# Reordering the last down-projection, the last weight split and the output of a two-layer transformer kernel

## What was changed

- **First reordering.** At `f = 14` VectorE runs `compressed_probs` ahead of `lo(U_UP)` instead of behind it.
- **Second reordering.** VectorE runs `up(1)` ahead of `lo(U_UP + 4)`.
- **The last split.** The last unit's `w_lo` is made by GpSimd (`lo_whole`) instead of VectorE (the last `lo_in_loop`).
- **The last two down units** go by token tile: banks 0 and 2 get both units first, then bank 1, then bank 3 (`closing_units`). The second-last unit's low pass for banks 1 and 3 is put behind tile 0.
- **The last 128 columns** of bank 3 get their last two passes in a PSUM bank of their own (`wk[:, 0, 0:128]`), which VectorE adds to the residual and squares itself.
- **The ending per tile.** The means move to VectorE (from GpSimd and ScalarE), GpSimd keeps `pow`; ScalarE scales columns 0 to 511 of each tile, VectorE the others; five transfers (256, 256, 256, 128 and 128 KB) write the output, tile 0 first.

```diff
@@ sync
-            for b in (2, 0, 1):
-                half, tt = divmod(b, 2)
-                cols = slice(half * 512, (half + 1) * 512)
-                if b:
-                    sp.wait_ge(out_rows, tt + 1)
-                else:
-                    sp.wait_ge(out_scaled, 1)
-                sp.dma_start(out[0, tt * P:(tt + 1) * P, cols], out_s[:, tt, cols]).then_inc(out_written, 16)
-            sp.wait_ge(out_written, 64)
+            sp.wait_ge(out_scaled, 1)
+            sp.dma_start(out[0, 0:P, 0:512], out_s[:, 0, 0:512]).then_inc(out_written, 16)
+            for n, (tt, c0, c1) in enumerate(((0, 512, D), (1, 512, 768), (1, 768, D))):
+                sp.wait_ge(out_rows, n + 1)
+                sp.dma_start(out[0, tt * P:(tt + 1) * P, c0:c1], out_s[:, tt, c0:c1]).then_inc(out_written, 16)
+            sp.wait_ge(out_written, 80)
@@ scalar
-            act.wait_ge(last_part, 1)
-            act.wait_ge(sq_ready, BANKS * 6)
-            nc.scalar.activation(last_r[:, 1, 0:1], last_sums[:, 1, 1:2], ACT.Identity, bias=last_r[:, 1, 3:4]) \
-                .then_inc(last_mean, 1)
...
-            last_scale(0)
-            last_scale(3)
+            last_square(0, 0)
+            last_square(1, 2)
+            last_scale(0, gained)
+            last_square(2, 1)
+            last_square(3, 3, LAST_COLS)
+            last_scale(1, last_xg)
             act.wait_ge(out_scaled, 2)
-            act.dma_start(out[0, P:T, 512:D], out_s[:, 1, 512:D]).then_inc(out_written, 16)
+            act.dma_start(out[0, P:T, 0:512], out_s[:, 1, 0:512]).then_inc(out_written, 16)
@@ gpsimd
             lo_back(U_FFN3, 4)
             lo_whole(U_FFN3 + 1)
+            lo_whole(U_FFN3 + 3 * FI - 1)
             pool.wait_ge(last_gain_in, 16)
...
+            last_gained(0, gained)
+            last_power(0)
+            last_gained(1, last_xg)
+            pool.wait_ge(sq_ready, BANKS * 5 + 3)
+            nc.gpsimd.tensor_scalar(last_r[:, 1, 3:4], last_sums[:, 1, 0:1], EPS, None, ALU.add).then_inc(last_part, 1)
+            last_power(1)
@@ vector
+                    if half and f == 14:
+                        compressed_probs()
                     if half and f >= 14:
                         lo(U_UP + f - 14)
...
-                if f == 14:
-                    compressed_probs()
...
             lo(U_UP + 3)
+            up(1)
             lo(U_UP + 4)
-            up(1)
             up(2)
...
-                if not first:
-                    lo_in_loop(i, base, 2 if last else 3)
+                if form == "middle":
+                    lo_in_loop(i, base, 3)
...
+            last_residual(0, acc[:, 0], x_bank(0))
+            last_residual(1, acc[:, 2], x_bank(2))
+            dve.wait_ge(sq_ready, BANKS * 5 + 2)
+            nc.vector.tensor_scalar(last_r[:, 0, 0:1], last_sums[:, 0, 0:1], last_sums[:, 0, 1:2], EPS, ALU.add, ALU.add) \
+                .then_inc(last_mean, 1)
+            last_residual(2, acc[:, 1], x_bank(1))
+            dve.wait_ge(x_ready, BANKS * 4 + 2)
+            last_rows(0, 512, D)
+            last_residual(3, acc[:, 3], x_bank(3))
+            end = x_bank(3)[:, LAST_COLS:512]
+            dve.wait_ge(x_ready, BANKS * 5)
+            last_residual(4, wk[:, 0, 0:512 - LAST_COLS], end)
+            dve.wait_ge(x_ready, BANKS * 5 + 1)
+            step(nc.vector.scalar_tensor_tensor(out=work[:, 4, 0:512 - LAST_COLS], in0=end, scalar=1.0 / D, in1=end,
+                                                op0=ALU.mult, op1=ALU.mult, accum_out=last_sums[:, 1, 2:3]))
+            dve.wait_ge(last_part, 1)
+            dve.wait_ge(sq_ready, BANKS * 6)
+            nc.vector.tensor_scalar(last_r[:, 1, 0:1], last_sums[:, 1, 2:3], last_sums[:, 1, 1:2], last_r[:, 1, 3:4],
+                                    ALU.add, ALU.add).then_inc(last_mean, 1)
+            last_rows(1, 512, 768)
+            last_rows(1, 768, D)
@@ tensor
-            def closing_unit(slot, count, h_count):
+            def closing_units(slot_a, slot_b, count, h_count):
...
+                pe.wait_ge(hi_done, count - 1)
+                pe.wait_ge(lo_done, count - 1)
+                pe.wait_ge(hl_out, h_count - 1)
+                for b in (0, 2):
+                    for n, w in ((0, ah), (0, al), (1, ah)):
+                        part(b, hhl, n, w)
+                for b in (1, 3):
+                    for n, w in ((0, ah), (0, al)):
+                        part(b, hhl, n, w)
                 pe.wait_ge(hi_done, count)
                 pe.wait_ge(hh_out, h_count)
+                for b in (0, 2):
+                    part(b, mhl, 0, bh, (0,))
                 pe.wait_ge(hh_out, h_count + 1)
+                for b in (0, 2):
+                    part(b, mhl, 0, bh, (1,))
                 pe.wait_ge(lo_done, count)
+                for b in (0, 2):
+                    part(b, mhl, 0, bl)
                 pe.wait_ge(hl_out, h_count)
+                for b in (0, 2):
+                    part(b, mhl, 1, bh).then_inc(acc_ready, 1)
+                for b in (1, 3):
+                    part(b, hhl, 1, ah)
+                    part(b, mhl, 0, bh)
+                    if b == 1:
+                        part(b, mhl, 0, bl)
+                        part(b, mhl, 1, bh).then_inc(acc_ready, 1)
+                part(3, mhl, 0, bl, c1=LAST_COLS)
+                part(3, mhl, 1, bh, c1=LAST_COLS).then_inc(acc_ready, 1)
+                end = wk[:, 0, 0:512 - LAST_COLS]
+                part(3, mhl, 0, bl, c0=LAST_COLS, dst=end, opens=True)
+                part(3, mhl, 1, bh, c0=LAST_COLS, dst=end).then_inc(acc_ready, 1)
```

More of the change, by code:

```diff
@@ L108 @@
 WIDE_MIX, WIDE_IN2 = 4, 3
-CLOSING = (0, 2, 1, 3)
+LAST_COLS = 384
 V_FFN1, V_MIX, V_FFN2, V_FINAL, V_MIX2, V_FFN3, V_FINAL2 = (8 * n for n in range(7))
@@ L1031, in _, with last_gained, last_power @@
             lo_whole(U_FFN3 + 1)
+            lo_whole(U_FFN3 + 3 * FI - 1)
             pool.wait_ge(last_gain_in, 16)
-            pool.wait_ge(x_ready, BANKS * 4 + 1)
-            nc.gpsimd.tensor_tensor(out_s[:, 0, 0:512], x[:, 0, 0:512], last_gain[:, 0:512], ALU.mult).then_inc(gained, 1)
-            for tt in range(2):
-                mean, power, root = (last_r[:, tt, n:n + 1] for n in range(3))
[L1037 to L1043, removed]
-                nc.gpsimd.tensor_tensor(root, mean, power, ALU.pow).then_inc(last_root, 1)
+            def last_gained(tt, done):
+                pool.wait_ge(x_ready, BANKS * 4 + 1 + 2 * tt)
+                nc.gpsimd.tensor_tensor(out_s[:, tt, 0:512], x[:, tt, 0:512], last_gain[:, 0:512], ALU.mult) \
+                    .then_inc(done, 1)
+            def last_power(tt):
+                pool.wait_ge(last_mean, tt + 1)
+                mean, power, root = (last_r[:, tt, n:n + 1] for n in range(3))
+                nc.gpsimd.tensor_tensor(root, mean, power, ALU.pow).then_inc(last_root, 1)
+            last_gained(0, gained)
[4 more added lines that the diff above has]
+            last_power(1)
         @block.vector
@@ L1700, in _, with last_residual, last_rows @@
             ffn3_step(FI - 1, "last")
-            def last_residual(n):
-                b = CLOSING[n]
+            def last_residual(n, new, old):
                 dve.wait_ge(acc_ready, BANKS * 4 + n + 1)
[L1705 to L1712, removed]
+                nc.vector.scalar_tensor_tensor(out=old, in0=new, scalar=0.5, in1=old, op0=ALU.mult, op1=ALU.add)                     .then_inc(x_ready, 1)
+            def last_rows(tt, c0, c1):
+                cols = slice(c0, c1)
                 dve.wait_ge(last_root, tt + 1)
@@ L1884, in parted_row_unit, with part @@
                 return mm
-            def closing_unit(slot, count, h_count):
-                wh, wl = k_n(w_hi[:, slot], 2), k_n(w_lo[:, slot], 2)
-                def part(b, w, n, closes=False, chunks=range(2)):
+            def closing_units(slot_a, slot_b, count, h_count):
+                (ah, al), (bh, bl) = (tuple(k_n(t[:, slot], 2) for t in (w_hi, w_lo)) for slot in (slot_a, slot_b))
+                def part(b, both, n, w, chunks=range(2), c0=0, c1=512, dst=None, opens=False):
                     half, tt = divmod(b, 2)
-                    cols, rows = slice(half * 512, (half + 1) * 512), slice(tt * P, (tt + 1) * P)
+                    cols, rows = slice(half * 512 + c0, half * 512 + c1), slice(tt * P, (tt + 1) * P)
@@ L1894, in part @@
                     for c in chunks:
-                        mm = nc.tensor.matmul(acc[:, b], mhl[:, c, n, rows], w[:, c, cols], start=False,
-                                              stop=closes and c == 1, skip_group_check=True)
-                    return mm
+                        mm = nc.tensor.matmul(acc[:, b, c0:c1] if dst is None else dst, both[:, c, n, rows], w[:, c, cols],
+                                              start=opens and c == 0, stop=False, skip_group_check=True)
@@ L1899, in closing_unit @@
+                    return mm
+                pe.wait_ge(hi_done, count - 1)
```

(23 more changed lines are left out.)

22 lines of the change are left out of this document (7 added, 15 removed).

## The program it belongs to

```python
h = x + 0.5 * ((conv(silu part) * conv(other part)) @ w_ffn_out_2)      # w_ffn_out_2: 2816 x 1024
out = h * rsqrt(mean(h * h, axis=-1) + 1e-6) * norm_final_2              # rows of 1024, 256 of them
```

## Where the time went without the edit

| what | value |
|---|---|
| median of 3 runs | 834.4 us (834.33 to 834.74) |
| the profiled execution, its own time | 834.21 us |
| its span in the profile | 832.4 us |
| PE busy | 823.4 us (99%) |
| DVE busy | 625.1 us (75%) |
| ACT busy | 439.5 us (53%) |
| POOL busy | 89.8 us (11%) |

### One profiled run, no edit

One profiled execution on the slowest core, in us unless ns is written; L12 is line 12 of the kernel. 1 busy time (PEld: TensorE's weight loads), 2 busy tenths in 40 slices (PEclk: granted clock), 3 DMA queues, 4 the chain that ended last, 5 costly groups with the idle time before them and its releaser, 6 DMA issues.

```text
span 832.4 us, 13214 instructions
## 1 busy us (share of the span) xinstructions
PE 823.4 (99%) x5041; PEld 711.0 (85%) x5041; DVE 625.1 (75%) x779; ACT 439.5 (53%) x559; POOL 89.8 (11%) x93
## 2 busy tenths in 40 slices
PE   9999999999999999999999999999999999999996
PEld 6888888888988888888888899878788988888895
DVE  5786766667977587667667779767874898998897
ACT  6555444546334554454444746566435556665664
POOL 0300000004450300000000317000003000000001
PEclk9999999999999999999999999999999999999999
DMA  8876566564844458756665594684545365466551
GB/s 260 304 239 213 188 194 204 170 201 151 254 153 151 152 185 259 246 194 201 198 205 152 130 243 125 175 259 150 177 157 181 118 204 200 151 206 216 183 176 52
DMA packets 115888, 157.69 MB, mean 189 GB/s; under 512 B 4445, under 2 KB 95997, under 8 KB 115725
## 3 DMA queue, kind: packets, MB, share of 16 engines
q1 hardware_dynamic: 113212, 150.56, 56.3%
q0 software_dynamic: 1392, 5.34, 1.9%
q10 hardware_dynamic: 1248, 1.32, 0.5%
HBM read 154.42 MB, written 1.07 MB: 187 GB/s over the span
## 4 chain that ended last, share of the span: by engine, by line
PE 96%; DVE 1%; DMA 1%; ACT 1%; issue 1%; POOL 0%; ACTq 0%; POOLq 0%; DVEq 0%
PE wk L1760 30%; PE acc L1882 20%; PE wk L1729 16%; PE wk L1768 16%; PE acc L1859 7%; PE acc L2173 1%; PE acc L1776 1%; PE wk L2209 1%; PE acc L1729 1%; DMA x<-in_x 1%; PE acc L2188 1%; PE wk L2246 0%; ACT w_hi L516 0%; PE acc L1895 0%; DVE w_lo L1061 0%
## 5 line engine op out<-in xcount | busy, mean ns | idle before, releaser
L1760 PE MATMUL wk<-xhl,w_hi 128*128 128x512 f32 x1104 | 268.9, 391 | 0.0
L1078 DVE TENSOR_TENSOR w_lo<-raw,w_hi 128x2048 fp32r<-128x2048 f32 x83 | 189.9, 2289 | 63.7 <-ACT w_hi L523 62.5
L1760 PEld LDWEIGHTS wk<-xhl,w_hi 128*128 128x128 f32 x1104 | 202.3, 188 | 39.3 <-issue 0.3
L523 ACT ACTIVATE w_hi<-raw 128x2048 fp32r<-128x2048 f32 x83 | 158.0, 1903 | 0.0
L1768 PEld LDWEIGHTS wk<-xhl,w_lo 128*128 128x128 f32 x1104 | 145.5, 191 | 8.0
L1768 PE MATMUL wk<-xhl,w_lo 128*128 128x256 f32 x1104 | 147.9, 282 | 0.0
L516 ACT ACTIVATE w_hi<-raw 128x2048 fp32r<-128x2048 f32 x51 | 97.0, 1911 | 53.7 <-PE wk L1729 28.4
L1061 DVE TENSOR_TENSOR w_lo<-raw,w_hi 128x2048 fp32r<-128x2048 f32 x44 | 101.3, 2302 | 24.9 <-ACT w_hi L516 24.7
L1882 PE MATMUL acc<-w_hi,hhl 128*128 128x512 f32 x480 | 119.4, 391 | 0.0
L1882 PEld LDWEIGHTS acc<-w_hi,hhl 128*128 128x128 f32 x480 | 88.2, 188 | 17.1
L1729 PE MATMUL wk<-xhl,w_hi 128*128 128x256 f32 x352 | 61.3, 286 | 0.0
(11 more groups left out here) (266 smaller groups left out, 977.9 us busy)
## 6 DMA issues: line engine op xcount, KB each, us to landing
raw<-in_ffn_w SPq DMA_DIRECT2D x64, 1024.0 KB, 5.3
raw<-in_w_in SPq DMA_DIRECT2D x24, 1024.0 KB, 7.2
raw<-in_w_ffn_in SPq DMA_DIRECT2D x22, 1024.0 KB, 5.0
raw<-in_w_ffn_out SPq DMA_DIRECT2D x11, 1024.0 KB, 4.9
raw<-in_w_out SPq DMA_DIRECT2D x8, 1024.0 KB, 4.9
arena<-bias_scratch POOLq DMA_DIRECT2D x4, 512.0 KB, 6.2
raw<-in_w_in SPq DMA_DIRECT2D x4, 512.0 KB, 7.0
raw<-in_cmp_w_k SPq DMA_DIRECT2D x2, 1024.0 KB, 5.5
```

Of the source, the lines that this page charges most:

```text
L523: nc.scalar.activation(w_hi[:, s], raw[:, s], ACT.Copy).then_inc(hi_done, 1)
L1078: nc.vector.tensor_tensor(w_lo[:, s], raw[:, s], w_hi[:, s].bitcast(F32), ALU.subtract) \
L1760: mm = nc.tensor.matmul(bank, wh[:, c, cols], xhl[:, c].rearrange("p n t -> p (n t)"), start=c == 0, stop=False, skip_group_check=True)
```

## A guess before measuring

TensorE's stream plus a 6.7 us ending was taken to bound the kernel. Reorderings -0.85, port stall +4.14 and ending -0.55 sum to +2.74, so 834.4 becomes 837.1 us; own range 836.2 to 838.0, eight in ten 832.8 to 840.0.

## Timing with the edit

New time over old: 1.0057, so slower.

The changed kernel took **839.4 us** (median of 4 runs, 838.99 to 839.89) against 834.4 (834.33 to 834.74): a ratio of **1.0057**, 95% interval 1.0045 to 1.0069. It is slower by 5.05 us, where 2.7 were forecast. The profiled execution has a span of 837.9 instead of 832.4, so 5.5 is what the trace has to explain (the profiled execution before lies 0.16 under its median, the one after 0.24 over).

A forecast was written before the change was run, and what follows sets the result against it.

The forecast's parts named there:

- the two reorderings: TensorE's waits at the transposes (0.56) and at 611.13 (0.33) close; taken together as -0.85 us.
- the stall by the port: GpSimd's last split blocks VectorE's taps; `h` comes 4.38 late and everything after it +4.14 us.
- the clock behind the stall: Rival, chance 0.22: TensorE's clock falls in the stall, slowing some 28 matmuls; +1.6 us, giving 838.7.
- the ending: After the last matmuls: an earlier last root and less output left to write; about -0.55 us, between -0.9 and +0.8.
- the rival without contention: Split and taps run side by side, `h` in time; -1.4 us, giving 833.0; chance 0.22.
- the port changes hands in pieces: Rival, chance 0.06: VectorE and GpSimd share the port piecewise; `h` or low weights 2.6 late, giving 835.6.
- if VectorE is first, as it waits on the root for less long, -0.2: In the ending, VectorE's scaling of tile 0 goes ahead of GpSimd's multiplication for tile 1; -0.2 us taken.
- the upper end given for that term: In the ending, GpSimd's multiplication goes first: VectorE's next residual 1.1 late, the root +0.6 us.
- the quarter behind the +1.6: Estimate that a quarter of the +6.5 us for half speed throughout applies to the matmuls after the stall.
- stood behind `h` and was covered by 24 matmuls: Reason why saving VectorE's own 2.29 us split of the last unit gives nothing.

The follow-up runs named there:

- the half of the split: The changed kernel with the last split shared: GpSimd the back 1024 columns, VectorE the front half behind `h`; 836.97 us, ratio 1.0029.
- the dummy matmuls: The changed kernel with 14 matmuls on zeros, into an unused PSUM bank, before TensorE's wait for the rounding; 837.96 us, ratio 1.0039.
- another execution: The changed kernel with GpSimd's multiplication for tile 1 held back until VectorE has scaled tile 0; 838.92 us, ratio 1.0051.

## Review

### Why the prediction was right on the port and short in two terms

Forecast and measured on the span, in us:

| term | forecast | measured |
|---|---|---|
| the two reorderings | -0.85 | -0.68 in after (-0.79 alone) |
| the stall by the port | +4.14 | 3.84 + 0.44 = +4.28 |
| the clock behind the stall | 0 in the likeliest case, +1.6 as a rival | +1.60 |
| the ending | -0.55 | +0.30 |
| sum | +2.74 | +5.5 |

**The reorderings** did what was said: both waits are gone, at about the size forecast (-0.68 and -0.79 in the traces, -1.1 in medians). The moved split delays no reader.

**The port** did, too. GpSimd takes it while VectorE is in its taps, keeps it to its end, and one tap is longer by 4.40; the rival without contention falls with this, and so does the one in which the port changes hands in pieces. What was open was whether one instruction of 4.6 us holds it throughout; the whole and the half of the split, with excesses of 4.40 and 2.18, show that it does. The Trainium skill, page "SBUF — State Buffer", section "SBUF: two separate sides", says this: of a VectorE instruction with two SBUF inputs and a GpSimd instruction that reads SBUF, whichever starts first has the shared pair of ports for its whole instruction, and the other blocks fully. The runs agree, to within the 0.22 by which the excess falls short of the instruction, from 4.62 us down to the power of one column, which grew from 0.57 to 0.99 beside a scaling of 0.74.

**The clock is the first step that failed.** The forecast let the 28 matmuls behind the stall run at once at full speed and kept the fall as a separate case with a chance of 0.22; against it stood that work comes back soon and that the earlier trace rows are one case. The runs decide for the fall: a stall of 1.5 (half of the split) cost no clock, those of 2.8 and 3.7 did, in all three profiles that have them without dummies. So the term that the sum put at nothing was +1.60, which the dummy matmuls gave back.

**The ending is the second.** The step that failed is "if VectorE is first, as it waits on the root for less long, -0.2". GpSimd itself computes the root, until 829.92, and its multiplication is the next instruction of its own queue, at 829.96; VectorE, which has to hear of the root, starts its scaling at 830.04, 0.08 later. The scaling loses 1.0, and the residual behind it comes 0.97 late. This was the upper end given for that term (the residual 1.1 late, the root +0.6), chosen against for a reason that read the order of the engines the wrong way round. With it, the forecast's own figures make +0.6 - 0.33 = +0.27, and +0.30 was measured: from the last four matmuls to the last root's first user it is 4.27 instead of 3.64, 0.63 more, and from there to the end 837.9 - 834.15 = 3.75, as forecast. With the scaling put first the ending is 7.09 in the full change and 7.35 without the last split, -0.63 and -0.37 against before; the forecast's -0.55 lies between.

**The number.** Both misses go one way. The measured 839.4 lies above the forecast's own range, 836.2 to 838.0, and above 838.75, to which the upper ends of its terms add up (834.4 - 0.85 + 4.4 + 0.8). It lies inside 832.8 to 840.0 because that range takes in part of the clock's case. With the two alternatives that the prediction priced and set aside, the sum would have been -0.85 + 4.14 + 1.6 + 0.27 = +5.16, or 839.6. That this is so near is luck in one term: the quarter behind the +1.6 was assumed, and the same stall cost 2.1 in another execution.

**The order by token tile.** One sentence was true only of the old order: that VectorE's split "stood behind `h` and was covered by 24 matmuls". With the first eight of the last unit it was 32, with 0.81 to spare. The new order has 20 matmuls instead of 24 ahead of the first use of the last rounding, and 24 instead of 32 ahead of the first use of the low weights. The forecast counted the first for the stall, of which 0.9 is this (the split alone, in the old order, makes TensorE 2.94 late, in the new one 3.84). It didn't count the second: VectorE's split, free in the old order, costs 1.0 in the new one.

### What to carry to other kernels

Before moving a large elementwise instruction to GpSimd because it is idle, list what VectorE executes in that time: here a VectorE instruction with two inputs in SBUF waited for nearly the whole of it, and on the critical chain one of 4.62 us cost 4.3. Where both engines wait on a result that GpSimd computes, GpSimd's next instruction came first here; a wait that orders the two took 0.7 to 0.9 us off the ending. A stall like that can also have a stretch at half the clock behind it, here 1.6 to 2.1 us on top of 4.3. And when matmuls are put in a new order, count again how many stand ahead of the first use of each operand: eight fewer turned a covered split into a wait.

### What the runs showed of the hardware that was not expected

The clock's fall and return are not tied to the stall in a fixed way. With the same work and the same stall, the granted clock fell at about 823.2 in one execution, 0.8 after matmuls were running again, and in another at about 820.4, in the middle of the idle time; it was back 4.2 and 5.2 us after work resumed. With the split alone in the kernel before, whose stall is 2.8, it fell 0.3 before work resumed and was back 3.1 after. Fourteen matmuls on zeros whose result nobody reads, 3.19 us in an otherwise idle stretch, kept it at full and were worth 1.46 us of the median.
